# Halved normalization output, a GpSimd subtraction and a reordered router stage in a two-layer attention, HGRN2 and MoE trunk

## The edit

The last operation of each normalization is made in two halves, each of which raises `x_ready`; in the first three of them a half is the columns that four of the eight transposes read (a strided view), in the last it is 512 neighbouring columns, stored at once. `turn_x`, the copies to `xT` and the router's (or first projection's) matmuls go by halves too. `x_lo` is computed on GpSimd instead of VectorE, and ScalarE makes `x_hi` of tile 1 after the router's sigmoid instead of ahead of the copy to `xT`. The fillers and the shared matmul between transposes and router matmuls go, as do the fillers between transposes and projection after the first MoE (and 3 of 14 ahead of them); one of seven units of shared matmuls that stood ahead of `positions()` now stands behind it, and two units move to the first expert groups. VectorE does `shared(layer, 0)` after the sort's permutation. In the normalizations after a MoE, tile 1's first statistics move behind tile 0's work (not in the last).

```diff
...
                 load_fixed(layer, 1, (1,), ())
                 load_item(k)
                 k += 1
-                sp.wait_ge(x_ready, 4 * layer + 2)
+                sp.wait_ge(x_ready, 8 * layer + 4)
                 load_fixed(layer, 1, (), (1,))
-                sp.wait_ge(xT_ps, 2 * (2 * layer + 2))
+                sp.wait_ge(xT_ps, 4 * (2 * layer + 2))
                 sp.wait_ge(x_split, TT * (layer + 1))
                 sp.dma_start(sh_down, shared_w_down[layer].rearrange("(p j) n -> p (j n)", j=FT)).then_inc(sdn_in, 16)
                 load_first_turn(layer)
...
                 with sp.Else():
                     sp.nop()
             for tt in range(TT):
-                sp.wait_ge(x_ready, 4 * (DEPTH - 1) + 3 + tt)
-                sp.dma_start(out[0, tt * P:(tt + 1) * P, :], x[:, tt, :]).then_inc(out_stored, 16)
-            sp.wait_ge(out_stored, 16 * TT)
+                for half in range(HALVES):
+                    cols = slice(half * BANK, (half + 1) * BANK)
+                    sp.wait_ge(x_ready, 4 * (2 * DEPTH - 1) + 2 * tt + half + 1)
+                    sp.dma_start(out[0, tt * P:(tt + 1) * P, cols], x[:, tt, cols]).then_inc(out_stored, 16)
+            sp.wait_ge(out_stored, 16 * TT * HALVES)
 
 
         @block.tensor
...
 
                 if b == 0:
                     pe.wait_ge(x_loaded[tt], 16)
-                else:
-                    pe.wait_ge(x_ready, 2 * (b - 1) + tt + 1)
-                for j in range(J):
-                    t = pe.transpose(ps[:, 2 * tt + j // 4, (j % 4) * P:(j % 4 + 1) * P],
-                                     x[:, tt, j:D:J], ident)
-                t.then_inc(xT_ps, 1)
+                for half in range(HALVES):
+                    if b:
+                        pe.wait_ge(x_ready, 4 * (b - 1) + 2 * tt + half + 1)
+                    for j in range(4):
+                        t = pe.transpose(ps[:, 2 * tt + half, j * P:(j + 1) * P],
+                                         x[:, tt, 4 * half + j:D:J], ident)
+                    t.then_inc(xT_ps, 1)
 
             def keep_warm(n):
 
                 for _ in range(n):
                     pe.matmul(ps[:, 7, :], place[:, 0, 0:P], place[:].rearrange("p u t -> p (u t)"), start=True, stop=True)
 
-            def xT_wait(b, tt):
-                pe.wait_ge(xT_act, 2 * b + tt + 1)
-                if b == 0 or tt == 1:
+            def xT_wait(b, tt, half):
+                if half and (b == 0 or tt == 1):
                     pe.wait_ge(xT_dve, b + tt + 1)
+                elif b == 0:
+                    pe.wait_ge(xT_act, tt + 1)
+                else:
+                    pe.wait_ge(xT_act, 3 * b + (half if tt == 0 else 2))
 
             def rows_unit(w, tt, n, js=range(J)):
 
...
             pe.wait_ge(ident_in, 16)
             turn_x(0, 0)
             keep_warm(3)
-            xT_wait(0, 0)
+            for half in range(HALVES):
+                xT_wait(0, 0, half)
             pe.wait_ge(first_in, 16)
             first_w = stream[:, 0, :].rearrange("p (j n) -> p j n", j=J)
             rows_unit(first_w, 0, 0, range(J // 2))
             turn_x(0, 1)
             rows_unit(item("in", 0, 0).rearrange("p (j n) -> p j n", j=J), 0, 0, range(J // 2, J))
-            xT_wait(0, 1)
+            for half in range(HALVES):
+                xT_wait(0, 1, half)
 
             def unit(n):
 
...
                 pe.wait_ge(router_in, 16 * (layer + 1))
                 for tt in range(TT):
                     turn_x(2 * layer + 1, tt)
-                    if tt == 0:
-                        keep_warm(4)
-                    else:
-                        shared_gate_up(0, range(1, 2))
-                    xT_wait(2 * layer + 1, tt)
                     for j in range(J):
+                        if j % 4 == 0:
+                            xT_wait(2 * layer + 1, tt, j // 4)
                         t = pe.matmul(ps[:, 4, tt * NE:(tt + 1) * NE], xT[:, j, tt * P:(tt + 1) * P], w_router[:, j, :],
                                       start=(j == 0), stop=(j == J - 1))
                     if tt == 0:
...
                     turn_pick(g + 1, 1, ((2, 2), False))
                     pe.wait_ge(shT_ev, TT * layer + 1)
                     turn_hidden(g, 0)
-                    shared_gate_up(1, range(2, J))
+                    shared_gate_up(1, range(J))
                     down(g, 0, 0, (1, 2), downs)
                     pe.wait_ge(hid_ok, g + 2)
                     down(g, 0, 1, (1, 2), downs)
...
                         for u in range(2):
                             step(it, u)
 
-                shared_gate_up(0, range(2, J))
-                shared_gate_up(1, range(0, 1))
+                shared_gate_up(0, range(1, J - 1))
                 positions()
-                shared_gate_up(1, range(1, 2))
+                shared_gate_up(0, range(J - 1, J))
                 pe.wait_ge(x_split, TT * (layer + 1))
                 base = layer * GROUPS
 
...
 
 
 
-            keep_warm(14)
+            keep_warm(11)
             for tt in range(TT):
                 turn_x(2, tt)
-                keep_warm(4)
-                xT_wait(2, tt)
-                rows_unit(item("in", 1, 0).rearrange("p (j n) -> p j n", j=J), tt, 12 + tt)
+                for half in range(HALVES):
+                    xT_wait(2, tt, half)
+                    rows_unit(item("in", 1, 0).rearrange("p (j n) -> p j n", j=J), tt, 12 + tt, range(4 * half, 4 * half + 4))
             n = 14
             for c in range(1, 5):
                 w = item("in", 1, c).rearrange("p (j n) -> p j n", j=J)
...
 
             def xT_copy(b, tt):
 
-                act.wait_ge(xT_ps, 2 * b + tt + 1)
-                n = 1 if b == 0 or tt == 1 else 2
-                f(xT[:, 0:4 * n, tt * P:(tt + 1) * P].rearrange("p (a j) t -> p a j t", a=n),
-                  ps[:, 2 * tt:2 * tt + n, :].rearrange("p a (j t) -> p a j t", j=4)).then_inc(xT_act, 1)
+                for half in range(1 if b == 0 or tt == 1 else HALVES):
+                    act.wait_ge(xT_ps, 4 * b + 2 * tt + half + 1)
+                    f(xT[:, 4 * half:4 * half + 4, tt * P:(tt + 1) * P],
+                      ps[:, 2 * tt + half, :].rearrange("p (j t) -> p j t", j=4)).then_inc(xT_act, 1)
 
             def out_copy(n, tt, hh, bank, gain):
 
...
                 f(oT[:, 4 * hh:4 * hh + 4, tt * P:(tt + 1) * P], ps[:, bank, :].rearrange("p (h t) -> p h t", h=4),
                   scale=gain).then_inc(oT_ev, 1)
 
-            def split_x(tt):
-
+            def split_x(n, tt):
+
+                act.wait_ge(x_ready, 4 * n + 2 * tt + 2)
                 f(x_hi[:, tt, :, :], x[:, tt, :].rearrange("t (p j) -> t j p", j=J)).then_inc(xhi_ok, 1)
 
             def layer_norm(n):
                 for tt in range(TT):
                     act.wait_ge(ln_var, 2 * n + tt + 1)
                     f(rstd[:, tt:tt + 1], eps_var[:, tt:tt + 1], ACT.Sqrt).then_inc(ln_std, 1)
-                    if n % 2 == 0:
-                        act.wait_ge(x_ready, 2 * n + tt + 1)
-                        split_x(tt)
+                    if n % 2 == 0 and tt == 0:
+                        split_x(n, 0)
                     if n < 3:
                         xT_copy(n + 1, tt)
 
...
             def experts(layer):
                 act.wait_ge(logit_ps, layer + 1)
                 f(score, ps[:, 4, 0:P].rearrange("p (a e) -> p a e", a=TT), ACT.Sigmoid).then_inc(score_ok, 1)
+                split_x(2 * layer, 1)
                 base = layer * GROUPS
 
                 def shared_silu(tt):
...
             layer_norm(3)
 
 
+        @block.gpsimd
+        def _(pool):
+            for layer in range(DEPTH):
+                for tt in range(TT):
+                    pool.wait_ge(xhi_ok, TT * layer + tt + 1)
+                    nc.gpsimd.tensor_tensor(x_lo[:, tt, :, :], x[:, tt, :].rearrange("t (p j) -> t j p", j=J),
+                                            x_hi[:, tt, :, :].bitcast(F32), ALU.subtract).then_inc(x_split, 1)
+
+
         @block.vector
         def _(dve):
             links = [0]
...
 
             def xT_copies(b):
                 for tt in range(TT) if b == 0 else (1,):
-                    dve.wait_ge(xT_ps, 2 * b + tt + 1)
+                    dve.wait_ge(xT_ps, 4 * b + 2 * tt + 2)
                     nc.vector.tensor_copy(xT[:, 4:8, tt * P:(tt + 1) * P],
                                           ps[:, 2 * tt + 1, :].rearrange("p (j t) -> p j t", j=4)).then_inc(xT_dve, 1)
 
...
                              op0=ALU.subtract, op1=ALU.mult))
                     dve.wait_ge(ln_std, 2 * n + tt + 1)
                     link(nc.vector.reciprocal(rstd[:, tt:tt + 1], rstd[:, tt:tt + 1]))
-                    stt(out=x[:, tt, :], in0=x[:, tt, :], scalar=rstd[:, tt:tt + 1], in1=w[:, D:2 * D],
-                        op0=ALU.mult, op1=ALU.add).then_inc(x_ready, 1)
+                    bias = w[:, D:2 * D]
+                    for half in range(HALVES):
```

(21 more changed lines are left out.)

## The program it belongs to

```python
for layer in range(DEPTH):                       # DEPTH = 2
    h = diff_attention(x, ...) if layer % 2 == 0 else hgrn2(x, ...)
    x = layer_norm(ALPHA * x + h, ln_gain[layer, 0], ln_bias[layer, 0])
    h = moe(x, moe_router[layer], moe_router_bias[layer], moe_w_gate_up[layer], moe_w_down[layer],
            shared_w_gate_up[layer], shared_w_down[layer])
    x = layer_norm(ALPHA * x + h, ln_gain[layer, 1], ln_bias[layer, 1])

def moe(...):                                    # 64 experts of width 256, 8 chosen of each token
    scores = sigmoid(x @ w_router)               # choice in groups: 4 of 8 groups, then the best 8
    y = routed_experts(x, idx, w, w_gate_up, w_down) + swiglu(x, ws_gate_up, ws_down)
```

## Where the time went without the edit

| what | value |
|---|---|
| time, median of 3 runs (lowest to highest) | 1302.02 us (1298.76 to 1304.57) |
| the profiled execution: time, span | 1303.77 us, 1302.0 us |
| busy in the span: TensorE, VectorE, ScalarE, GpSimd | 94%, 22%, 26%, 0% |
| mean granted TensorE clock | 0.983 of full |
| router stages (end of normalization to the sorted table) | about 157 to 176 us and 813 to 832 us |
| expert stages | about 175 to 635 us and 831 to 1290 us |
| DMA in the 32.6 us slices of the expert stages | 408 to 428 GB/s in nearly all |
| same steps in the second layer: last ScalarE `x_hi` start, router matmuls of tile 1 start | 814.18 us, 816.87 us |
| after the first MoE: end of the last `x_ready` operation, the next block of HGRN weights landed | 643.7 us, 660.8 us |
| last `x_ready` operation of the run: start, length | 1297.64 us, 1.28 us |

### Profiler output for the unedited kernel

One profiled execution on the slowest core, in us unless ns is written; L12 is line 12 of the kernel. 1 busy time (PEld: TensorE's weight loads), 2 busy tenths in 40 slices (PEclk: granted clock), 3 DMA queues, 4 the chain that ended last, 5 costly groups with the idle time before them and its releaser, 6 DMA issues.

```text
span 1302.0 us, 19274 instructions
## 1 busy us (share of the span) xinstructions
PE 1223.4 (94%) x7421; PEld 618.3 (47%) x7422; DVE 290.1 (22%) x671; ACT 342.3 (26%) x881; POOL 0.2 (0%) x4
## 2 busy tenths in 40 slices
PE   9998999999999888889999999999999998888996
PEld 4444554444444444344468555544444443344442
DVE  1233541101111111110305833511111111111013
ACT  1234323212222222222114531332222222222212
POOL 0000000000000000000000000000000000000000
PEclk9999999999999999999999999999999999999988
DMA  8363669999999999999863337699999999999995
GB/s 292 130 270 117 234 270 419 415 413 420 425 424 424 427 427 423 425 424 421 345 220 131 131 109 279 255 420 408 424 411 424 423 427 425 426 425 424 427 418 232
DMA packets 66212, 455.15 MB, mean 350 GB/s; under 512 B 5984, under 2 KB 6384, under 8 KB 30832
## 3 DMA queue, kind: packets, MB, share of 16 engines
q1 hardware_dynamic: 66160, 454.41, 85.3%
HBM read 453.34 MB, written 1.05 MB: 349 GB/s over the span
## 4 chain that ended last, share of the span: by engine, by line
PE 71%; DMA 23%; DVE 2%; ACT 2%; issue 1%; SPq 0%; DVEq 0%
PE ps L815 23%; DMA odd<-in_moe_w_gate_up 21%; PE ps L608 9%; PE ps L854 9%; PE ps L786 5%; PE ps L865 5%; PE ps L619 4%; PE ps L635 4%; PE ps L876 2%; DMA stream<-in_hgrn_w_in 1%; PE ps L965 1%; PE ps L830 1%; PE ps L954 1%; PE ps L837 1%; ACT work L1238 1%
## 5 line engine op out<-in xcount | busy, mean ns | idle before, releaser
L1238 ACT ACTIVATE work<-ps 128x512 f32<-128x512 f32 (+3 forms) x254 | 120.3, 476 | 598.0 <-PE ps L815 415.7
L815 PE MATMUL ps<-odd,work 128*64 128x512 f32 x832 | 198.5, 632 | 29.9 <-DMA odd<-in_moe_w_gate_up 29.9
L815 PE MATMUL ps<-stream,work 128*32 128x512 f32 x736 | 162.5, 593 | 12.2 <-DMA w_gu<-in_moe_w_gate_up 10.2
L815 PE MATMUL ps<-w_gu,work 128*32 128x512 f32 x768 | 169.5, 594 | 0.0
L608 PE MATMUL ps<-stream,xT 128*128 128x512 f32 x320 | 142.9, 597 | 1.0 <-DMA stream<-in_attn_w_in 0.8
L1903 DVE TENSOR_TENSOR y_lo<-ps,y_hi 128x512 fp32r<-128x512 f32 x104 | 71.9, 691 | 302.1 <-ACT y_hi L1238 302.1
L815 PEld LDWEIGHTS ps<-odd,work 128*64 128x64 f32 x832 | 65.5, 145 | 149.5 <-issue 149.5
L1898 DVE SCALAR_TENSOR_TENSOR work<-work,small,ps 128x256 f32<-128x256 f32 x52 | 25.0, 481 | 470.2 <-ACT work L1238 455.6
L786 PE MATMUL ps<-pick,x_hi 128*128 128x256 f32 x416 | 114.2, 307 | 0.0
L786 PEld LDWEIGHTS ps<-pick,x_hi 128*128 128x128 f32 x416 | 78.8, 190 | 58.9 <-issue 58.9
L786 PE MATMUL ps<-pick,x_lo 128*128 128x256 f32 x416 | 103.4, 282 | 0.0
(11 more groups left out here) (225 smaller groups left out, 1071.9 us busy)
## 6 DMA issues: line engine op xcount, KB each, us to landing
w_gu<-in_moe_w_gate_up SPq DMA_DIRECT2D x40, 2048.0 KB, 21.1
odd<-in_moe_w_gate_up SPq DMA_DIRECT2D x40, 2048.0 KB, 23.0
w_dn<-in_moe_w_down SPq DMA_DIRECT2D x52, 1024.0 KB, 22.8
odd<-in_moe_w_down SPq DMA_DIRECT2D x48, 1024.0 KB, 20.5
stream<-in_moe_w_gate_up SPq DMA_DIRECT2D x20, 2048.0 KB, 14.5
stream<-in_moe_w_down SPq DMA_DIRECT2D x24, 1024.0 KB, 20.8
odd<-in_moe_w_gate_up SPq DMA_DIRECT2D x24, 1024.0 KB, 13.3
w_gu<-in_moe_w_gate_up SPq DMA_DIRECT2D x16, 1024.0 KB, 15.4
```

The costliest lines, as they stand in the source:

```text
L815: t = pe.matmul(ps[a:b, bank, :], xg[:, u, j, a:b], gate_block(s, j), start=(j == 0), stop=(j == J - 1))
L1238: return nc.scalar.activation(out_, in_, func, **kw)
```

## Measured

New time over old: 1.0061, so slower.

The changed kernel takes 1310.56 us (median of 12 runs, 1305.50 to 1314.16) against 1303.16 us before (12 runs): ratio 1.0061, 95% interval 1.0049 to 1.0074. The prediction was 1298 us, range 1294 to 1303.

What follows compares the result with a forecast made beforehand. Both expert stages were taken as limited by DMA, starting with the sorted order. From 1302 us, 4.5 us for earlier positions and 0.3 for the store came off, 0.8 for GpSimd was added: 1298 us, range 1294 to 1303.

Steps and rivals of the forecast that it cites:

- GpSimd's price: Subtraction moved to GpSimd: estimated 4 us, ending just ahead of the gathers, VectorE slowed beside it; 0.8 us lost for both layers.
- the weights queued hide them: First expert groups: two more units of shared matmuls cost TensorE 1.7 us, but queued weights hide this.
- whatever brings the order earlier moves the whole stage: Expert stages: limited by DMA, which runs dry just before awaiting the sorted order, so an earlier order moves the whole stage.
- The earlier positions: Router stages: earlier logits and one unit less of shared matmuls gain 1.8 us and 2.7 us, together 4.5 us.
- one unit less: Between logits and positions: one shared-matmul unit fewer, about 0.87 us, gives at most 1.2 us; counted as 0.7.
- The halved store: End of the kernel: making the last store in halves gives perhaps 0.3 us.
- The start of the sum: Whole kernel: 1302 us, the time from which the forecast's gains and losses were counted.
- nothing is gained there: After the first MoE: no gain, since the HGRN weights land at 660.8 us behind a full queue.
- The strongest other way: First gathers: a 10 us GpSimd subtraction delays each layer's by some 4.5 us, about 1310 us; slower overall: 0.08.

## Afterwards

### Why the prediction was wrong

**The main cause.** The new GpSimd subtraction of tile 1 falls into the middle of VectorE's routing chain. There a VectorE comparison of 16 columns with two SBUF inputs took 2.22 us instead of 0.17 us and ended with the subtraction. Ahead of the positions TensorE has six units of shared-expert matmuls instead of seven, and they were done before the choice of the experts was there: it stood idle for 1.6 us in each layer, and behind that its clock ran partly at 1.2 GHz, which cost another 1.6 us. Besides, the two units moved to the first expert groups cost 1.7 us in each layer, with or without the subtraction. With the subtraction cut to a sixteenth the kernel took 1304.25 us; with the shared matmuls alone put back (eight units ahead of the positions) 1304.08 us, although the comparison still took 2.23 us; with both 1303.28 us; against 1310.56 us for the whole change and about 1303.1 us before. Either edit removes 6.3 to 6.5 us of the 7.4 us lost, as either one takes away the idle time and the lower clock behind it: the loss comes from the two parts together.

**The step that failed: GpSimd's price.** The prediction let the subtraction take 4 us, watched whether it would hold up the gathers, named a slowing of VectorE without working out which operation it would meet, and took off 0.8 us for all of it in both layers; cutting the subtraction small gave back 6.3 us. The subtraction takes 2.84 us and ends 4.2 us before the first gather, so there it costs nothing. It costs in VectorE's queue: 2.05 us in each layer, and 0.9 us more in the first, where the normalization's operation over 1024 columns took 2.18 instead of 1.28 us beside tile 0's subtraction. With the same subtraction on GpSimd in the kernel before, placed 5 us earlier against the routing, the comparison kept its 0.17 us and the time was that of before (ratio 1.0003). The Trainium skill, in SBUF — State Buffer, section "Who interferes with whom", says that a VectorE instruction with two SBUF inputs contends with a GpSimd instruction that reads SBUF, and that the ports they share are locked by the one that comes first, so that the other is blocked fully and not slowed. The trace agrees to within 0.2 us: the comparison ended 0.03 us behind the subtraction, and the operation over 1024 columns, which overlapped tile 0's subtraction for 1.11 us, became 0.90 us longer. Operations with one input in the same 2.84 us kept their length (a MATCH_REPLACE8 0.15 us in both kernels).

**What was not priced at all: the clock behind the wait.** From VectorE's read of the positions to the order of the experts it took 5.4 us in the kernel before and with either edit, and 7.0 us in the changed kernel, in both layers. That is 1.6 us more for the same instructions, at a mean granted clock of 0.72 from 172 to 178 us and from 830 to 836 us, where it is 1.00 in the kernel before. Fillers ahead of the router do not help, as the idle time lies behind it: with them this step still took 7.0 us, and the kernel 1310.18 us.

**The second step that failed: "the weights queued hide them".** The prediction put the two units of shared matmuls moved to the first expert groups at nothing. From the order to the weight load that waits for the last shared matmul it took 25.1 us instead of 23.4 us in every kernel with that part, and VectorE's scaling of the last tile after the first MoE follows that load by 441.5 to 442.4 us in all eight kernels traced. Moved alone into the kernel before, the two units brought the order 1.0 us forward and the load 0.7 us back in each layer, and the DMA share from 250 to 260 us fell from 1.01 to 0.88. So the argument that whatever brings the order earlier moves the whole stage was wrong, too. By the traces this step cost 3.4 us in both layers.

**What was right.** The earlier positions were forecast at 1.8 us (logits 1.1 us, one unit less 0.7 us) and 2.7 us (2.0 and 0.7 us). Once the subtraction was cut small they were 1.7 us (0.84 and 0.85 us) and 2.6 us (1.78 and 0.86 us), by the mechanism named. In the whole change the second layer's logits came 1.78 us earlier as well, but the first layer's came 0.55 us later than before: the normalization's operation beside tile 0's subtraction was 0.9 us longer, and the granted clock was 0.72 from 158 to 164 us. The 1.7 us of moved matmuls give the first gain back in full and most of the second. The halved store was forecast at 0.3 us; from the start of the last scaling operation to the end it is 5.3 us instead of 5.9 us. The start of the sum was 1302 us, of three executions; over twelve the kernel before takes 1303.16 us, so 1.1 us of the miss lie there.

**Smaller: after the first MoE.** The forecast said that nothing is gained there, and nothing is. Without the fillers TensorE waits 3.5 to 4.9 us for the HGRN weights in four kernels, and the 256 matmuls behind that wait took 57.6 to 58.4 us; in three kernels with fillers, which waited 1.1 to 1.8 us, they took 55.52 us. But the kernel before has the fillers too, and in its trace the wait was 2.76 us and the matmuls took 56.99 us. From the scaling of tile 1 to the end of these matmuls it is 76.5 to 77.2 us in the four kernels without fillers, 73.0 to 74.5 us in the three with them, and 77.1 us in the kernel before. So the traces put the loss anywhere between nothing and 4 us, and it stays open. With all else near even, the three edited kernels stand 0.08 to 0.15% above the kernel before, and two of their three intervals reach a ratio of 1.

**The strongest other way.** It gave 1310 us, and the time is that, but by a mechanism that did not happen: it let a GpSimd operation of 10 us hold up the gathers. A number that fits is no evidence for its story.

**Open.** Two idle times of TensorE for which the profile shows no cause, 2.2 us in the second expert stage of two traces and 2.45 us in the HGRN part of a third, make single traces differ by 2 to 4 us. The clock's fall at 158 us stood in the trace of the changed kernel but not in those of three edited kernels, whose TensorE had waited about as long for the same DMA (1.25 us, against 1.09 to 1.25 us). Why it falls in one and not in another was not tested.

### What to carry to other kernels

Before work goes to an idle GpSimd, list which VectorE operations with two SBUF inputs will run beside it: here one of 16 columns waited for GpSimd's end. Put the work beside operations with one input or beside VectorE's own waits. A filler or other work of TensorE and the wait that it covers belong together: work moved off a place where TensorE seems to wait for nobody can uncover a wait there, and then the lower clock. In a stage limited by DMA, find out by a trace which event its end keeps a fixed distance to, before a microsecond is counted as gained or hidden.

### What was not expected of the hardware

- A VectorE operation over 16 columns went from 0.17 to 2.22 us beside a GpSimd subtraction; the operations with one input beside it kept their lengths.
- GpSimd's subtraction over 1024 columns with a strided view took 2.84 us, 1.4 times VectorE's 2.09 us. The Trainium skill, GPSIMD Engine Reference, section "Engine selection", puts operations with two inputs at about twice VectorE's time; here the measurement decides.
- 1.6 us without work ahead of the positions were followed by a mean granted clock of 0.72 over 6 us, in which 1.6 us were lost. The length of the idle time alone does not tell: 1.82 us of waiting for the HGRN weights, in the kernel with the fillers back, were followed by 1.00.
